# A two-layer decoder step on eight cores: another form of the seven products in the paired gate and down passes

**Profile.** One profiled execution on the slowest core, in us unless ns is written; L12 is line 12 of the kernel. 1 busy time (PEld: TensorE's weight loads), 2 busy tenths in 40 slices (PEclk: granted clock), 3 DMA queues, 4 the chain that ended last, 5 costly groups with the idle time before them and its releaser, 6 DMA issues.

```text
span 3946.1 us, 64144 instructions; the slowest of 8 cores (3939.6 to 3946.3 us)
## 1 busy us (share of the span) xinstructions
PE 3840.4 (97%) x24561; PEld 1904.6 (48%) x24561; DVE 2722.6 (69%) x3607; ACT 945.1 (24%) x1608; POOL 148.4 (4%) x279
## 2 busy tenths in 40 slices
PE   6999899999999999999999989999999999999998
PEld 3444344444444445444544444444444444544445
DVE  4988677764567865677769886777536677566635
ACT  3221222113322202222322222112233221022302
POOL 0000000000000000000000000000000000000000
PEclk9999999999999999999999999999999999999999
DMA  9425244447544584435773334444584346734364
GB/s 229 76 51 87 39 83 78 75 71 204 119 75 79 99 203 105 80 70 126 183 165 69 60 54 81 75 75 80 121 198 76 73 78 161 178 69 81 70 163 127
DMA packets 89178, 412.52 MB, mean 105 GB/s; under 512 B 9904, under 2 KB 25520, under 8 KB 62512
## 3 DMA queue, kind: packets, MB, share of 16 engines
q0 software_dynamic: 40624, 272.91, 39.6%
q1 hardware_dynamic: 27936, 83.66, 6.6%
q10 hardware_dynamic: 20320, 51.87, 3.6%
HBM read 620.38 MB, written 60.91 MB: 173 GB/s over the span
## 4 chain that ended last, share of the span: by engine, by line
PE 88%; DVE 4%; DMA 3%; issue 3%; SPq 1%; ACT 0%; DVEq 0%; ACTq 0%
PE PS L359 25%; PE PS L350 25%; PE PS L545 15%; PE PS L668 8%; PE PS L360 4%; DVE AR L1184 2%; DMA AR<-sa 2%; PE PS L615 2%; PE PS L609 2%; DVE AR L1187 2%; PE PS L451 2%; PE PS L578 1%; PE PS L762 1%; DMA oc<-AR 1%; PE PS L701 1%
## 5 line engine op out<-in xcount | busy, mean ns | idle before, releaser
L1184 DVE TENSOR_TENSOR AR<-PS,AR 128x512 f32<-128x512 f32 (+10 forms) x1263 | 834.7, 687 | 923.9 <-PE PS L360 485.6
L359 PE MATMUL PS<-AR 128*128 128x512 bf16 x5104 | 1348.6, 381 | 37.6 <-ACT AR L988 21.7
L350 PE MATMUL PS<-AR 128*128 128x512 bf16 x5104 | 1168.5, 380 | 25.9 <-DVE AR L1206 17.9
L1184 DVE TENSOR_TENSOR AR<-AR 128x512 bf16<-128x512 bf16 (+14 forms) x1255 | 923.1, 780 | 173.6 <-ACT AR L1028 42.6
L360 PE MATMUL PS<-AR 128*128 128x81 bf16 (+2 forms) x5104 | 1020.6, 200 | 0.0
L1187 DVE SCALAR_TENSOR_TENSOR AR<-AR 128x1137 f32<-128x1137 f32 (+6 forms) x954 | 928.6, 1013 | 58.2 <-PE PS L350 11.6
L359 PEld LDWEIGHTS PS<-AR 128*128 128x128 bf16 x5104 | 497.1, 97 | 650.9 <-issue 49.4
L350 PEld LDWEIGHTS PS<-AR 128*128 128x128 bf16 x5104 | 480.3, 98 | 593.8 <-issue 36.9
L545 PE MATMUL PS<-AR 128*128 128x512 bf16 x2688 | 597.8, 380 | 7.6 <-DVE AR L1184 7.2
L360 PEld LDWEIGHTS PS<-AR 128*128 128x128 bf16 x5104 | 502.8, 99 | 41.2 <-issue 1.9
L1062 ACT ACTIVATE AR<-AR 128x1137 f32<-128x1137 f32 x176 | 219.2, 1245 | 819.4 <-DVE AR L1184 788.7
(11 more groups left out here) (134 smaller groups left out, 1321.7 us busy)
## 6 DMA issues: line engine op xcount, KB each, us to landing
AR<-wb POOLq DMA_DIRECT2D x152, 1024.0 KB, 9.5
AR<-wb POOLq DMA_DIRECT2D x22, 2048.0 KB, 17.0
x_d<-AR ACTq DMA_DIRECT2D x80, 552.5 KB, 12.1
AR<-x_d SPq DMA_DIRECT2D x80, 552.5 KB, 5.4
AR<-wd POOLq DMA_DIRECT2D x24, 1408.0 KB, 13.3
AR<-wr POOLq DMA_DIRECT2D x48, 256.0 KB, 7.5
AR<-x SPq DMA_DIRECT2D x16, 552.5 KB, 5.7
AR<-wd POOLq DMA_DIRECT2D x8, 896.0 KB, 9.9
```

What stands on the lines that cost most here:

```text
L350: i = e.matmul(ps[:, 0:512], lhs(k), rhs(k, o, o + 512), start=k == 0, stop=k == nk - 1)
L359: i = e.matmul(ps[:, 0:512], lhs(k), rhs(k, o + 512, o + 1024), start=k == 0, stop=k == nk - 1)
L1184: return D.done(e.tensor_tensor(out=out, in0=in0, in1=in1, op=op), *name)
```

**Old kernel.**

| | before |
|---|---|
| median of 3 runs | 3960.62 us (3958.01 to 4099.54) |
| span of the profiled execution | 3946.1 us |
| its slowest and fastest core | 3946.3 and 3939.6 us |
| TensorE (PE) busy | 3840.4 us (97%) |
| VectorE (DVE) busy | 2722.6 us (69%) |
| ScalarE (ACT) busy | 945.1 us (24%) |
| TensorE on the chain that ended last | 88% |

**Computes.**

```python
for l in range(DEPTH):
    xn = rmsnorm(x, norm_mix[l])
    a_in, a_gate, g_u, g_v, c_b, c_c, c_h, p_in, gate_logits = jnp.split(xn @ w_in[l], split_points, axis=-1)
    ...
    g = jax.nn.sigmoid(gate_logits).reshape(B, T, N_BRANCH, D_MODEL)
    merged = g[:, :, 0] * br_a + g[:, :, 1] * br_b + g[:, :, 2] * br_c + g[:, :, 3] * br_d
    x = x + merged @ w_o[l]
    h, st = causal_dwconv(rmsnorm(x, norm_ffn[l]) @ ffn_up[l], past_ffn[l], ffn_dw[l])
    s_ffn.append(st)
    h_g, h_v = jnp.split(h, 2, axis=-1)
    x = x + (jax.nn.silu(h_g) * h_v) @ ffn_down[l]
```

**Change tried.** Winograd's form of the seven products replaces the one before. It needs four sums of weight blocks and four of token blocks. TensorE adds P6, P7 and P4 into the bank that holds P1, and P3 into the bank that holds P5. Between them the running value is read out of the bank: ScalarE copies it to SBUF after P6 and after P7 (`u2`, `u3`); the value after P1 is copied by ScalarE in the gate pass and added to the row of `x` by VectorE in the down pass (`c1`). The next product into that bank waits for the read. P2 has a bank of its own. Down passes alternate between banks 0 to 3 and 4 to 7. The first pass of a down stage runs its products in parts (`late=2`).

```diff
--- before.py
+++ after.py
+    def sums_23(w):
+
+        n = depth(w)
+        a21 = SLO[SLOT[w]] + 128 * n
+        pair = bv(SWO, 4 * (a21 - SWO)).rearrange("p (x k) -> p x k", x=2)[:, :, 0:n * 128]
+        out = bv(SWO + 64 * n, 2 * n * 128).rearrange("p (x k) -> p x k", x=2)
+        a11 = bv(SLO[SLOT[w]], n * 128).unsqueeze(1).broadcast_to([128, 2, n * 128])
+        return out, pair, a11
@@ -535,41 +540,76 @@
                     at["wuse", w] = P.n
                     at["buse", bi] = P.n
 
+            def taken(w):
+
+                if w[0] == "P":
+                    e.wait_ge(s.act_done, at["c1", w])
+                else:
+                    e.wait_ge(s.dve_done, at["c1", w])
+
+            def seven(w, banks, b11, b21, b22, t1, t2, t3, t4, ends, late=0):
+
+                n = depth(w)
+                v = raw(w)
+
+                def product(name, ps, lhs, rhs, fresh=False, k0=0, k1=n):
+                    for k in range(k0, k1):
+                        i = e.matmul(ps, lhs(k), rhs(k), start=fresh and k == 0, stop=k == n - 1,
+                                     skip_group_check=True)
+                    if k1 == n:
+                        P.done(i, name, w)
+
+                def p1():
+                    product("m1", pa, lambda k: v[:, 0, k, :], b11, fresh=True)
+
+                def p5():
+                    pc = qslot("C", w, bank=banks[2])
+                    e.wait_ge(s.dve_done, at["s1", w])
+                    product("m5", pc, lambda k: summed(w, 1)[:, k, :], t1, fresh=True)
+                    return pc
+
+                def p6(k0=0, k1=n):
+                    taken(w)
+                    e.wait_ge(s.dve_done, at["s2", w])
+                    product("m6", pa, lambda k: summed(w, 2)[:, k, :], t2, k0=k0, k1=k1)
+
+                def p2(k0=0, k1=n):
+                    product("m2", pb, lambda k: v[:, 0, n + k, :], b21, fresh=True, k0=k0, k1=k1)
+
+                pa = qslot("A", w, bank=banks[0])
+                pb = qslot("B", w, bank=banks[1])
+                landed(w)
+                p1()
+                if late == 1:
+                    p2()
+                    pc = p5()
+                    p6()
+                elif late == 2:
+                    pc = p5()
+                    p6(0, n - 1)
+                    p2(0, n - 1)
+                    e.wait_ge(s.dve_done, at["acs", w[1], w[2], n - 1])
+                    p6(n - 1, n)
+                    p2(n - 1, n)
+                else:
+                    pc = p5()
+                    p6()
+                    p2()
+                e.wait_ge(s.act_done, at["u2", w])
+                if late == 1:
+                    e.wait_ge(s.dve_done, at["xd", w[1]])
+                product("m7", pa, lambda k: summed(w, 3)[:, k, :], t3)
+                ends()
+                e.wait_ge(s.act_done, at["u3", w])
+                product("m4", pa, lambda k: v[:, 1, n + k, :], t4)
+                e.wait_ge(s.dve_done, at["c22", w])
+                e.wait_ge(s.dve_done, at["s4", w])
+                product("m3", pc, lambda k: summed(w, 4)[:, k, :], b22)
+
             def gate_pair(j):
...
-                    ends()
-                    outer()
+                    e.wait_ge(s.dve_done, at["ex", l])
+                seven(w, (6, 2, 7), lambda k: xrow(k)[:, 0:512], lambda k: xrow(8 + k)[:, 0:512],
+                      lambda k: xrow(8 + k)[:, 512:1024], lambda k: ex(0, k), lambda k: ex(1, k),
+                      lambda k: xrow(k)[:, 512:1024], lambda k: ex(2, k), ends, late=1 if j == 0 else 0)
                 at["wuse", w] = P.n
 
...
-                    product(f, lambda k: summed(w, 7)[:, k, :], lambda k: EP[22 + k], "m7", k0, k1)
-                    e.wait_ge(s.dve_done, at["sw6", w])
-                    product(g, lambda k: summed(w, 6)[:, k, :], lambda k: EP[11 + k], "m6", k0, k1)
-                at["fg", w] = P.n
-                ps = pslot("52", w, bank=1)
-                e.wait_ge(s.dve_done, at["sw5", w])
-                product(ps[:, 0:512], lambda k: summed(w, 5)[:, k, :], lambda k: hi(k)[:, 512:1024], "m5", 0, n)
-                e.wait_ge(s.dve_done, at["sw2", w])
-                product(ps[:, 512:1024], lambda k: summed(w, 2)[:, k, :], lambda k: lo(k)[:, 0:512], "m2", 0, n)
-                t = qslot("h", w, bank=3)
-                for x in range(2):
-                    for k in range(2 * n):
-                        i = e.matmul(t[:, 81 * x:81 * x + 81], v[:, x, k, :], AC[:, k, 1024:T], start=k == 0,
-                                     stop=k == 2 * n - 1)
-                P.done(i, "h", w)
+                b = 4 * (p % 2)
+                seven(w, (b + 1, b, b + 2), lambda k: AC[:, k, 0:512], lambda k: AC[:, n + k, 0:512],
+                      lambda k: AC[:, n + k, 512:1024], lambda k: EP[k], lambda k: EP[11 + k],
+                      lambda k: AC[:, k, 512:1024], lambda k: EP[22 + k], ends, late=2 if p == 0 else 0)
                 at["wuse", w] = P.n
 
             def down_by_rows(h, p):
@@ -1017,24 +1018,41 @@
                         A.done(act(out=MIX[:, c, 0:T], in_=S2[c], func=AF.Silu,
                                    scale=PRM[:, O_CLG + 4 * l + c:O_CLG + 4 * l + c + 1],
                                    bias=PRM[:, O_CLB + 4 * l + c:O_CLB + 4 * l + c + 1]), "mixa", l, c)
+            def first_copy(w, to):
+
+                e.wait_ge(s.pe_done, at["m1", w])
+                A.done(act(out=to, in_=pq("A", w), func=AF.Copy), "c1", w)
+
+            def later_copies(w, u2, u3):
+
+                e.wait_ge(s.pe_done, at["m6", w])
+                A.done(act(out=u2, in_=pq("A", w), func=AF.Copy), "u2", w)
+                e.wait_ge(s.pe_done, at["m7", w])
+                A.done(act(out=u3, in_=pq("A", w), func=AF.Copy), "u3", w)
+
             for j in range(24):
                 w = ("P", l, 0, j)
...
+                    e.wait_ge(s.dve_done, at["c11", ("P", l, 0, j - 1)])
+                else:
+                    e.wait_ge(s.dve_done, at["mg", l, "p", 3])
+                first_copy(w, S0G)
                 if j < 2:
                     e.wait_ge(s.dve_done, at["mg", l, "p", 3])
...
-                        continue
-                    A.done(act(out=XG[:, m, PRE:PRE + T], in_=xd(h, m), func=AF.Copy,
-                               scale=PRM[:, O_NM + 16 + m:O_NM + 17 + m]), "xg", "m1", "q", m)
-                    at["xg", "m1", "p", m] = A.n
-                    if m > 2:
-                        e.wait_ge(s.dve_done, at["ssadd", "m1", m - 2])
-                    A.done(act(out=SQD[m % 2] if m else ss("m1", 0, T), in_=xd(h, m), func=AF.Square), "sq", "m1", m)
-                    XT[b_].by([e.dma_start(out=x2_d[m], in_=xd(h, m))], "xt", l, h, m)
+                    if p:
+                        rows_out((2 * p - 2, 2 * p - 1))
+                    if w != TURN:
+                        if p:
+                            e.wait_ge(s.dve_done, at["u23", ("D", l, h, p - 1)])
+                        later_copies(w, U2D, U3D)
+                if not (l and h):
+                    rows_out((14, 15))
 
...
-                tt(ex(0, k), lo[:, 0:512], hi[:, 512:1024], ADD)
-                tt(ex(1, k), lo[:, 0:512], lo[:, 512:1024], ADD)
-                tt(ex(2, k), hi[:, 0:512], hi[:, 512:1024], ADD)
-
-            def weights(w, which=(5, 2)):
+                tt(ex(0, k), lo[:, 512:1024], lo[:, 0:512], SUB)
+                own()
+                tt(ex(1, k), hi[:, 512:1024], ex(0, k), SUB)
+                own()
+                tt(ex(2, k), hi[:, 0:512], ex(1, k), SUB)
+
+            def weights_123(w):
+
                 e.wait_ge(s.u_landed[SLOT[w]], at["w", w])
-                for i in which:
-                    if before(w) == TURN:
-                        e.wait_ge(s.pe_done, at["wuse", TURN])
-                    elif before(w):
-                        e.wait_ge(s.pe_done, at["m%d" % i, before(w)])
-                    out, in0, in1, op = weight_sum(w, i)
-                    tt(out, in0, in1, op, "sw%d" % i, w)
+                old = before(w)
+                a11, a12, a21, a22 = blocks(w)
+                if old == TURN:
+                    e.wait_ge(s.pe_done, at["wuse", TURN])
+                elif old:
+                    e.wait_ge(s.pe_done, at["m5", old])
+                if w == TURN:
+                    tt(summed(w, 1), a11, a12, ADD, "s1", w)
+                    e.wait_ge(s.pe_done, at["m7", old])
+                    tt(summed(w, 2), a21, a22, ADD, "s2", w)
+                    return
+                tt(summed(w, 1), a21, a22, ADD, "s1", w)
+                if old and old != TURN:
+                    e.wait_ge(s.pe_done, at["m7", old])
+                own()
+                out, pair, twice = sums_23(w)
+                tt(out, pair, twice, SUB, "s2", w)
+
+            def weights_4(w):
+
+                old = before(w)
+                if old and old != TURN:
+                    e.wait_ge(s.pe_done, at["m3", old])
+                own()
```

(212 more changed lines are left out.)

60 lines of the change are left out of this document (16 added, 44 removed).

**Outcome.** Change in run time: +1.6%.

| | before | after |
|---|---|---|
| all executions, first timing: median | 4030.08 us (4 runs, 3958.01 to 4107.52) | 4055.69 us (4 runs, 4001.65 to 4392.47) |
| ratio after / before, first timing | | 1.0156, 95% interval 1.009 to 1.0222 |
| ratio in a second timing beside the experiments | | 1.0072, 95% interval 1.0045 to 1.0099 |
| median span of a die whose clock was undisturbed, second timing | 3946.7 us (22 dies) | 3990.6 us (13 dies) |

The kernel became slower, by about 1%: both intervals are above 1. Part of the executions in the ratios had the four cores of one die at a slightly lower clock, in the second timing mostly those of the kernel before, so that its ratio comes out low.

A forecast was written before the change was run, and what follows sets the result against it. The prediction took TensorE to bound the kernel where the change acts. Waits of 31 us plus 2 us for later rows minus 6 us saved made +27 us, so 3987 us was expected, with a range of 3964 to 4006 us.

The forecast's parts named there:

- No gain from VectorE's lighter work: Additions taken off VectorE, which isn't the limit where the change acts: most of what this saves buys nothing.
- The wait at the first passes: First pass of each of three down stages: P6 waits until P1 is read; 10 to 11 us each, 31 us.
- What holds the read: Down passes: VectorE reads P1 by adding it to the row of x, which must have landed; first stage, 1368.37.
- The savings: About 3 us at the first gate passes and 3 us of short waits between down passes, 6 us off.
- Later passes: Rows of x in later passes, now also needed earlier, may add some 2 us.

**Why the prediction missed the size.**

The time went up because, in the first pass of each of the three down stages, the product P6 adds into the bank of P1 and so waits until VectorE has read P1, which VectorE does only behind the last values of the up stage and when the row of x has landed. TensorE stood 13.55, 14.03 and 13.52 us there. With P1 copied out by ScalarE instead in these three passes, 35.0 of the 43.9 us came back. With a copy by VectorE in its own order, which needs no row, 17.0 us came back.

- **No gain from VectorE's lighter work.** The forecast said that most of what VectorE saves buys nothing. It was so: VectorE was busy 259 us less, and the gate stage of the second layer took 410.4 us after 410.1.
- **The wait at the first passes.** The forecast named this wait, its cause and its place, and priced it at 10 to 11 us a stage, 31 us in all. This term was too small. The first and third stage grew by 11.9 and 11.7 us; the second by 17.7, of which 3.6 are short waits between later passes, so some 14 belong here: 37.6 us in all. Two steps made the difference. One is the clock. In the first stage P6 started 1364.2 - 1345.2 = 19.0 us after the last up product, close to the 1369.0 - 1349.4 = 19.6 that the forecast had, but the pass ended after 35.3 us and not after 33.5 (1380.5 - 1345.2; the end is 1375.68 plus 22 of the 77 products that took 16.79 us). The forecast let all products behind the wait take 0.22 us each. The first 22 took 6.83 us instead of 4.8, because the granted clock was 0.50 in the first 3.8 us, half speed, that is the lower level of 1.2 GHz; P7 then waited 0.62 us more for ScalarE's read. The other is that the first stage stood for all three. In the second the kernel before lost less (0.16 and 2.39 us of waits in its first pass, and 3.49 in the first stage), so the same late read cost more.
- **What holds the read.** The forecast said that VectorE reads P1 by adding it to the row of x, and put the read where VectorE's first addition to the rows stood. That time holds both the row's landing and VectorE's earlier work, but the forecast named only the landing: a VectorE copy that needs no row gave back 17.0 us, ScalarE's copy 35.0.
- **The savings.** The forecast took off 3 us for the first gate passes and 3 us of short waits between down passes. The first came about: in the first layer the wait before the gate products fell from 6.4 to 4.2 us and the gate stage from 412.8 to 411.1 us, 3.9 us together. The second failed: between down passes no time was gained, and new waits came.
- **Later passes.** The forecast put 2 us on rows that are needed earlier in later passes. Four waits of about 0.9 us each in the second stage and 2.4 us before the last pass of layer 0 make 6.0 us. They are not rows that land late. In the four, VectorE reads P1 behind its weight sums and two sums of squares; before the last pass, TensorE waits for a bank of PSUM that VectorE empties behind the same work.

The sum was 31 + 2 - 6 = +27 us. The terms became 37.6 + 6.0 - 3.9 = 39.7 us, and some 4 us more lie scattered over stages that the change leaves alone, with a cause that stays open; the loss measured at the full clock was 43.9 us. So the direction and the main cause held, and the size did not: the wait was priced too low, and a saving was counted that didn't come. The time on record of the first timing, 4055.69 us, lies above the range that ended at 4006. A loss of 43.9 us on 3960.62 us would be 4004.5 us, just inside it; that is owed to the width of the range and not to the sum.

The forecast had no term of its own for VectorE's order. The Trainium skill, "PSUM — Partial Sum Buffer", section "Engine vs sequencer instructions", states that the queues of ScalarE, VectorE and GpSimd are strictly first in, first out; the trace agrees, as the read of P1, ready at 1347.8, came at 1363.28, behind 10.8 us of older work and a wait of 4.73 us for the row.

**What to carry to other kernels.**

A bank that several products add into turns each reader between them into a gate for TensorE: look at the first pass behind a stage change, where the reader's queue is full and its other operand is not loaded, and not only at the steady state. Let the reader be an engine that is idle then, and copy to spare SBUF rather than add to data that has to land first. Additions taken from an engine that isn't the limit give little back: of 259 us, only 3.9 us at the first gate stage can be seen, and whether the lighter work or the new order of the products gave them isn't shown.

**What the runs showed of the hardware.**

One idle time of 3.5 us was followed by half clock, and about the same sum of idle time in four pieces, of 1.76 us at most, was not. Windows of core 5, of the kernel before, of the kernel after, and of the changed kernel with ScalarE's copy (stretch, PE busy, then the other engines, then granted clock, DMA share and GB/s):

```profile
1347.20:1350.70 3.50, 0.02 (x1) 0.05 (x2) 3.50 (x6) 0.00 (x0) 0.53 (x1) 1.00 0.65 89
1350.70:1354.10 3.40, 3.40 (x9) 1.25 (x10) 3.09 (x5) 1.50 (x4) 0.00 (x0) 0.53 1.01 212
```

```profile
1350.67:1364.20 13.53, 0.01 (x1) 0.00 (x1) 7.94 (x10) 1.15 (x1) 0.00 (x0) 0.64 0.67 202
1364.20:1368.00 3.80, 3.77 (x9) 1.31 (x10) 0.00 (x0) 0.00 (x0) 0.00 (x0) 0.50 0.23 92
```

```profile
1350.00:1355.00 5.00, 4.00 (x20) 1.65 (x18) 4.63 (x4) 1.87 (x3) 0.00 (x0) 1.00 0.83 178
1355.00:1360.00 5.00, 2.61 (x12) 0.88 (x11) 3.05 (x6) 0.60 (x1) 0.00 (x0) 1.00 0.31 89
```

In the kernel before, the products behind the wait of 3.5 us ran at a granted clock of 0.53 for 3.4 us; behind the 13.5 us of the kernel after it was 0.50 for 3.8 us. A shorter idle time had the same effect: behind the 2.39 us in the second down stage of the kernel before, the granted clock was 0.50 from 1843.2 to 1845.2 us. With ScalarE's copy, TensorE was busy only 2.61 of 5 us in one stretch and the clock stayed at 1.00 (2.4 GHz). So the longer wait cost hardly more clock than the short one had: TensorE's busy time on core 5 rose from 3842.2 to 3847.4 us only, though the mean granted clock of the core fell from 0.992 to 0.986. Much of that fall lies in the idle time itself, where the clock stood at 0.64 and nothing ran.
